# Gathering the sorted expert choices during the last experts instead of after them

**Profiler page.** One profiled execution on the slowest core, in us unless ns is written; L12 is line 12 of the kernel. 1 busy time (PEld: TensorE's weight loads), 2 busy tenths in 40 slices (PEclk: granted clock), 3 DMA queues, 4 the chain that ended last, 5 costly groups with the idle time before them and its releaser, 6 DMA issues. The chain is left out here.

```text
span 1502.5 us, 18793 instructions
## 1 busy us (share of the span) xinstructions
PE 1416.3 (94%) x6452; PEld 984.0 (65%) x6452; DVE 890.9 (59%) x1670; ACT 680.8 (45%) x1040; POOL 319.2 (21%) x200
## 2 busy tenths in 40 slices
PE   7999999999997998999989999999999999999955
PEld 5577777667775587844457777666766766766622
DVE  3123555545564476368856766766766766666428
ACT  3234445545555351120046566556566565565300
POOL 1000000000000000000014434434434434434153
PEclk9999999999999999799999999999999999999978
DMA  9411211213203636422259999999999999999366
GB/s 307 151 57 57 84 57 58 84 50 119 85 29 72 209 112 218 143 110 109 88 190 333 363 366 361 350 359 359 356 362 355 351 354 351 351 357 340 139 255 260
DMA packets 103983, 327.14 MB, mean 218 GB/s; under 512 B 15792, under 2 KB 55280, under 8 KB 79344
## 3 DMA queue, kind: packets, MB, share of 16 engines
q1 hardware_dynamic: 79568, 269.37, 50.4%
q0 software_dynamic: 22848, 56.66, 10.4%
q10 hardware_dynamic: 1504, 0.30, 0.1%
HBM read 313.69 MB, written 37.75 MB: 234 GB/s over the span
## 5 line engine op out<-in xcount | busy, mean ns | idle before, releaser
L1302 DVE TENSOR_TENSOR halves<-floats,halves 128x4096 fp32r<-128x4096 f32 x64 | 283.2, 4425 | 152.5 <-ACT halves L952 152.5
L697 POOL DMA_INDIRECT y_rows<-floats,small x64 | 202.8, 3169 | 377.6 <-ACT floats L986 358.3
L1931 PE MATMUL bank<-floats,floats 128*128 128x512 f32 x512 | 233.8, 599 | 6.7 <-issue 2.3
L1907 PE MATMUL bank<-halves,halves 128*128 128x512 f32 x512 | 231.9, 453 | 3.1 <-DVE halves L1404 1.7
L952 ACT ACTIVATE halves<-floats 128x4096 fp32r<-128x4096 f32 x64 | 231.7, 3621 | 0.0
L1568 PE MATMUL bank<-halves,halves 128*128 128x512 f32 (+3 forms) x552 | 206.2, 374 | 4.0 <-DVE halves L1059 1.7
L1909 PE MATMUL bank<-halves,halves 128*128 128x512 f32 x512 | 202.0, 394 | 0.0
L1570 PE MATMUL bank<-halves,halves 128*128 128x512 f32 (+3 forms) x552 | 201.7, 365 | 0.0
L1569 PE MATMUL bank<-halves,halves 128*128 128x512 f32 (+3 forms) x552 | 201.3, 365 | 0.0
L1908 PE MATMUL bank<-halves,halves 128*128 128x512 f32 x512 | 199.6, 390 | 0.0
L1931 PEld LDWEIGHTS bank<-floats,floats 128*128 128x128 f32 x512 | 92.2, 190 | 104.2 <-issue 97.6
(11 more groups left out here) (253 smaller groups left out, 1937.2 us busy)
## 6 DMA issues: line engine op xcount, KB each, us to landing
floats<-in_exp_w_gate_dram SPq DMA_DIRECT2D x64, 1024.0 KB, 7.9
floats<-in_exp_w_up_dram SPq DMA_DIRECT2D x64, 1024.0 KB, 16.1
floats<-in_exp_w_down_dram SPq DMA_DIRECT2D x64, 1024.0 KB, 16.6
floats<-in_w_in_dram SPq DMA_DIRECT2D x24, 1024.0 KB, 5.5
floats<-in_nsa_w_k_dram SPq DMA_DIRECT2D x4, 1024.0 KB, 13.5
floats<-in_nsa_w_v_dram SPq DMA_DIRECT2D x4, 1024.0 KB, 9.9
gate_rows<-floats POOLq DMA_DIRECT2D x16, 256.0 KB, 3.6
floats<-gate_rows SPq DMA_DIRECT2D x4, 1024.0 KB, 24.2
```

Source lines behind the costliest of these rows:

```text
L697: pool.indirect_dma_start(y_dram, bass.IndirectOffsetOnAxis(ap=idyr[0:CAP, r:r + 1], axis=0), y[0:CAP, r % 2, :], None, bounds_check=last_ ...
L1302: dve.tensor_tensor(gu_lower(r), gu_raw(r), gu_upper(r), ALU.subtract).then_inc(e_lower, 1)
L1907: mm(dst, xgh[:, r % 2, k, :], wh[:, :, k, :], start=(k == 0), stop=False)
L1931: last = mm(bank[5 + half][:, :], hT[:, r % 2, k, :], dn[:, k, 512 * half:512 * half + 512], start=(k == 0), stop=(k == NF - 1))
```

**Starting point.**

| what | us |
|---|---|
| median of three runs (lowest, highest) | 1498.86 (1498.26, 1503.97) |
| the profiled execution: its own time | 1504.23 |
| the profiled execution: span of the trace | 1502.5 |
| TensorE busy in the span | 1416.3 (94%) |
| VectorE busy | 890.9 (59%) |
| ScalarE busy | 680.8 (45%) |
| GpSimd busy | 319.2 (21%) |
| all gathers from `y_rows` (L736), first start to last start | 1438.5 to 1479.5 |

**Reference program.**

```python
_, eidx = lax.top_k(jnp.where(exp_mask, biased, NEG), TOP_K)
...
def expert_block(args):
    tok, wb, e = args
    xb = x_pad[tok]
    h = jax.nn.silu(xb @ w_gate[e]) * (xb @ w_up[e])
    return (h @ w_down[e]) * wb[:, None].astype(xb.dtype)
...
y = jnp.zeros((T + 1, D), x.dtype).at[buf_tok].add(yb.reshape(P, D))[:T]
shared = (jax.nn.silu(xt @ sh_gate) * (xt @ sh_up)) @ sh_down
return (y + shared).reshape(B, S, D)
...
x = layer_norm(ALPHA * x + ffn + ple, ln2_g[i], ln2_b[i])
```

**Patch.** The gathers are ordered by choice, not by tile: `gather_choice(k)` gathers choice k of all four tiles. Each of the 32 blocks has its own place in SBUF (the weight buffers of experts that are done). In the path that runs here (no expert above 112 tokens) choices 7, 6 and 5 are gathered ahead of the scatters of experts 60, 61 and 62, choices 4 and 3 ahead of the scatter of expert 63, and 2, 1 and 0 behind it; each waits until the scatter of expert 63 - k has landed, and until its place is free. TensorE adds choices 7, 6 and 5 in eight banks, VectorE adds 4, 3, 2 and 1 to `acc`, TensorE then adds `acc` and choice 0 to the banks. The norm reads the banks directly and has one fused operation fewer. Ahead of the experts the last 448 rows of `y_rows` are written with zeros.

```diff
+PE_CHOICES, DVE_CHOICES = (7, 6, 5), (4, 3, 2, 1)
...
+        rows_at = [[40960 + D * i for i in range(NT)], [28672, 29696, 45056, 46080]]
+        rows_at += [[o + D * i for i in range(NT)] for o in
+                    (gu_upper_at[1], gu_upper_at[0], gu_at[3], gu_at[2], gu_at[1], gu_at[0])]
+
+        def last_rows(i, k):
+            return at(rows_at[k][i], D)
...
+            for r in range(NR):
+                pool.dma_start(y_dram[YROWS - CAP * (NR - r):YROWS - CAP * (NR - r - 1), :],
+                               xg[0:CAP, r, :]).then_inc(rows_zero, 16)
+            pool.wait_ge(rows_zero, 16 * NR)
...
+            def rows_but_the_last(b):
                 for r in range(NR):
                     gather(b, 0, r)
-                last = NEXP // NR - 1
-                with pool.Fori(0, last) as it:
+                with pool.Fori(0, NEXP // NR - 1) as it:
                     for r in range(NR):
                         gather(b, it + 1, r)
                         scatter(b, it, r)
+
+            def rows_landed(b, e):
+
+                for s in range(2):
+                    pool.wait_ge(scattered[s], 16 * (NEXP // 2 * b + (e - s) // 2 + 1))
...
+            def gather_choice(k):
+                for i in range(NT):
+                    pool.indirect_dma_start(
+                        last_rows(i, k), None, y_dram,
+                        bass.IndirectOffsetOnAxis(ap=dest[:, i, k:k + 1], axis=0),
+                        bounds_check=last_row, oob_is_err=False).then_inc(choice_in[k] if k else first_choice_in[i], 16)
+
+            rows_but_the_last(0)
             pool.wait_ge(cnt_ready, 1)
             most = pool.value_load(cnt[0:1, 0:1], min_val=0, max_val=T)
             with pool.If(most > CAP):
...
+            with pool.If(most < CAP + 1):
+
+                for r, choices in enumerate(([(7, 61)], [(6, 62)], [(5, 63)], [(4, 64), (3, 63)])):
+                    for k, ups in choices:
+                        pool.wait_ge(gu_done, ups)
+                        rows_landed(0, NEXP - 1 - k)
+                        gather_choice(k)
+                    scatter(0, NEXP // NR - 1, r)
+                pool.wait_ge(gu_done, NEXP)
+                for k in (2, 1, 0):
+                    rows_landed(0, NEXP - 1 - k)
+                    gather_choice(k)
+                pool.nop()
...
+            for k in DVE_CHOICES:
+                dve.wait_ge(choice_in[k], 16 * NT)
+                for i in range(NT):
+                    flink(dve.tensor_tensor(acc[:, i, :], acc[:, i, :], last_rows(i, k), ALU.add))
+                    if k == DVE_CHOICES[-1]:
+                        dve.nop().then_inc(rows_added, 1)
+            for i in range(NT):
+                total = [bank[2 * i + half][:, :] for half in range(2)]
                 dve.wait_ge(rows_summed, i + 1)
...
-                flink(dve.tensor_scalar(acc[:, i, :], acc[:, i, :], mv[:, 0:1], rstd, ALU.subtract, ALU.mult))
                 if i == 0:
                     dve.wait_ge(ln2_in, 32)
-                flink(dve.tensor_tensor(acc[:, i, :], acc[:, i, :], ln2[:, 0, :], ALU.mult))
-                dve.tensor_tensor(acc[:, i, :], acc[:, i, :], ln2[:, 1, :], ALU.add).then_inc(out_ready, 1)
+                for c in range(2):
+                    cols = slice(512 * c, 512 * c + 512)
+                    last = dve.scalar_tensor_tensor(acc[:, i, cols], total[c], mv[:, 0:1], ln2[:, 0, cols],
+                                                    ALU.subtract, ALU.mult)
+                flink(last)
+                dve.scalar_tensor_tensor(acc[:, i, :], acc[:, i, :], rstd, ln2[:, 1, :],
+                                         ALU.mult, ALU.add).then_inc(out_ready, 1)
...
+            for k in PE_CHOICES:
+                pe.wait_ge(choice_in[k], 16 * NT)
+                for i in range(NT):
+                    if k == PE_CHOICES[0] and i == 2:
+                        pe.wait_ge(y_out, 2 * turn(0, NEXP // NR - 1, NR - 1) + 2)
+                    add_to_total(i, last_rows(i, k), start=k == PE_CHOICES[0])
+            for i in range(NT):
+                pe.wait_ge(rows_added, i + 1)
+                add_to_total(i, acc[:, i, :])
+            for i in range(NT):
+                pe.wait_ge(first_choice_in[i], 16)
+                add_to_total(i, last_rows(i, 0), stop=True).then_inc(rows_summed, 1)
```

More of the change, by code:

```diff
@@ L211, in build @@
         dest = at(51712, 32).bitcast(U32).rearrange("p (i k) -> p i k", i=NT)
-        def last_rows(n):
-            return at(n * D, D) if n < NT * TOPK - 4 else at(40960 + (n - NT * TOPK + 4) * D, D)
+        rows_at = [[40960 + D * i for i in range(NT)], [28672, 29696, 45056, 46080]]
[3 more added lines that the diff above has]
+            return at(rows_at[k][i], D)
         def rt(n, w=256):
@@ L327, in build @@
             "cnt_ready", "hot_ready", "hot_used", "idx_done", "idx_used"))
-        xg_zero = sem("xg_zero")
+        xg_zero, rows_zero = sem("xg_zero"), sem("rows_zero")
         pool_turn = sem("pool_turn")
@@ L339, in build @@
                              "ht_out", "y_done", "y_out"))
[L340 to L343, removed]
+        rows_summed, rows_added = sem("rows_summed"), sem("rows_added")
+        choice_in = [None] + [sem(f"choice_in{k}") for k in range(1, TOPK)]
+        first_choice_in = [sem(f"first_choice_in{i}") for i in range(NT)]
         out_ready, stored = sem("out_ready"), sem("stored")
@@ L700, in scatter @@
                     bounds_check=last_row, oob_is_err=False).then_inc(scattered[r % 2], 16)
-            def expert_rows(b):
+            def rows_but_the_last(b):
                 for r in range(NR):
                     gather(b, 0, r)
-                last = NEXP // NR - 1
-                with pool.Fori(0, last) as it:
+                with pool.Fori(0, NEXP // NR - 1) as it:
                     for r in range(NR):
@@ L709, in expert_rows @@
                         scatter(b, it, r)
-                for r in range(NR):
[L711 to L715, removed]
+            def rows_landed(b, e):
+                for s in range(2):
+                    pool.wait_ge(scattered[s], 16 * (NEXP // 2 * b + (e - s) // 2 + 1))
+            def expert_rows(b):
+                rows_but_the_last(b)
+                for r in range(NR):
+                    scatter(b, NEXP // NR - 1, r)
+                rows_landed(b, NEXP - 1)
+            def gather_choice(k):
[5 more added lines that the diff above has]
+            rows_but_the_last(0)
             pool.wait_ge(cnt_ready, 1)
@@ L718, in _ @@
             with pool.If(most > CAP):
+                for r in range(NR):
+                    scatter(0, NEXP // NR - 1, r)
+                rows_landed(0, NEXP - 1)
                 expert_rows(1)
@@ L728, in _ @@
                     pool.nop()
+                for k in range(TOPK - 1, -1, -1):
+                    gather_choice(k)
                 pool.nop()
[L731 to L739, removed]
+            with pool.If(most < CAP + 1):
[4 more added lines that the diff above has]
+                        gather_choice(k)
+                    scatter(0, NEXP // NR - 1, r)
+                pool.wait_ge(gu_done, NEXP)
+                for k in (2, 1, 0):
+                    rows_landed(0, NEXP - 1 - k)
+                    gather_choice(k)
+                pool.nop()
         @block.scalar
@@ L1520, in flink @@
                 dve.wait_ge(final, links_f[0])
+            for k in DVE_CHOICES:
[4 more added lines that the diff above has]
+                        dve.nop().then_inc(rows_added, 1)
             for i in range(NT):
+                total = [bank[2 * i + half][:, :] for half in range(2)]
                 dve.wait_ge(rows_summed, i + 1)
[L1524 to L1532, removed]
                 for c in range(2):
-                    last = dve.bn_stats(stats[:, c, :], acc[:, i, 512 * c:512 * c + 512])
+                    last = dve.bn_stats(stats[:, c, :], total[c])
                 flink(last)
@@ L1975, in _, with add_to_total @@
                 pe.nop()
-            for i in range(NT):
[L1978 to L1986, removed]
+            def add_to_total(i, rows, start=False, stop=False):
+                for half in range(2):
+                    last = mm(bank[2 * i + half][:, :], ident, rows[:, 512 * half:512 * half + 512],
+                              start=start, stop=stop)
+                return last
+            for k in PE_CHOICES:
[4 more added lines that the diff above has]
+                    add_to_total(i, last_rows(i, k), start=k == PE_CHOICES[0])
+            for i in range(NT):
+                pe.wait_ge(rows_added, i + 1)
[3 more added lines that the diff above has]
+                add_to_total(i, last_rows(i, 0), stop=True).then_inc(rows_summed, 1)
 _INS = ["x", "p", "w_in", "nsa_pe_k", "nsa_w1_k", "nsa_w2_k", "nsa_pe_v", "nsa_w1_v", "nsa_w2_v", "swa_sinks",
```

**Outcome.** The edit saved 0.93% of the run time.

| | before | changed |
|---|---|---|
| median us, eight runs each (lowest to highest) | 1502.84 (1498.26 to 1513.40) | 1490.62 (1483.31 to 1493.03) |
| ratio (95% interval) | | 0.9907 (0.9879 to 0.9936) |
| profiled execution: its own time, span | 1504.23, 1502.5 | 1489.06, 1487.3 |
| start of the down product of expert 62 | 1419.25 | 1420.42 |
| from there to the end of the span | 83.3 | 66.9 |

The change made the kernel 0.93% faster (0.64 to 1.21%). The last two rows of the table place the difference: until the down product of expert 62 the changed kernel was 1.2 us behind (1.1 of it already at 588 us, ahead of anything that the change touches), and behind it 16.4 us ahead.

A forecast was written before the change was run, and what follows sets the result against it. The tail was taken to be bound by 32 serial gathers; with twelve or more moved early, first total 1466 + norms 19 + store 3 = 1488 us, 14 before 1502.5. Predicted 1485.5 us, range 1480 to 1492.

The forecast's parts named there:

- What bounds the end before: Behind the experts: 32 gathers, one in 1.32 us, then three adds of 1.25 us, norm and store until 1502.5 us.
- What stays behind the last products: Tail: expert 63's scatter out near 1437 us, choice 1 in near 1455, choice 0 and VectorE's adds done near 1460.
- TensorE's sums: Tail: 1.8 us per tile and choice, twelve early ones fit before 1455, five more give the first total at about 1466.
- The norms in series: VectorE at the end: four norms of 4.8 us (5.5 less about 0.7 by fusing), 19 us; the store adds 3.
- The zeros at the front: Before the experts: four writes of zeros, hidden because GpSimd sat idle 36.6 us before its first gather.
- The sum: End of the span: 1466 + 19 + 3 = 1488 us, 14 us before 1502.5.
- The way to the other side: Last experts: gathers issued at 3.17 us hold back the last scatters, about 1508 us; chance of slower 0.03.
- The smaller risk: Tail: TensorE at 1.2 GHz for the sums, after waiting for VectorE, costing about 5 us.

The follow-up runs named there:

- only twelve early gathers: Against the changed kernel, choices 4 and 3 gathered behind the scatter of expert 63 instead of ahead of it; one run, 1500.47 us.

**Why the prediction was right.**

The main cause of the outcome: 20 of the 32 gathers moved into times when GpSimd was idle between the last scatters, and VectorE's adds moved ahead with them. In the profiles the time from the down product of expert 62 to the end of the span fell from 83.3 to 66.9 us, 16.4 us. The last gather went out 34.1 us after the start of that product instead of 60.2. Neither half does it: with all gathers put back behind the last scatter, and everything else as changed, that time was 91.3 us and the kernel slower than before (ratio 1.0081, 1.0048 to 1.0113); with the early gathers but the old tile-by-tile sums it was 77.3 us (ratio 0.9985, 0.9957 to 1.0012, no difference that can be told). Together, and with the fused norm, they gave 0.9907 (0.9879 to 0.9936). The fused norm is a third part: with the norm alone put back in its old form a tile took 1.33 us more, 5.3 us in four, and the time was 74.0 us. So of the 16.4 us early gathers alone bring 6.0, adding by choice on top of them 3.3 to 5.1 (74.0 us, of which 1.7 were TensorE's sums at a low clock), and the fused norm 5.3. Each of these is of one profiled execution; the medians of the two kernels are 12.2 us apart.

The steps of the prediction, in turn:

- **What bounds the end before.** It said: 32 gathers in a row at 1.32 us, then the last tile's adds, norm and store. The rate is right: a gather goes out every 1.30 us in the profile before, with all gathers put back behind the last scatter, and in the changed kernel. What it left out is TensorE's sum of the last tile: in the profile before the end hangs on the gather issued at 1470.14 us, the first of the last tile, which landed 8.0 us later; TensorE then summed from 1478.28 to 1488.80, and VectorE's part began at 1488.84. The seven gathers behind it landed while TensorE and VectorE were at work. The forecast did not suffer, since it took 1502.5 us as measured.
- **What stays behind the last products.** It put the last scatter near 1437 us, choice 1 landed near 1455 and choice 0 near 1460, VectorE's adds done near 1460. Measured: the scatter at 1437.78, the last gather of choice 1 issued at 1448.50, landed 6.0 us later, the last add done at 1459.98. The estimate of one issue period per gather, and 6 to 8 us to landing, was enough, since GpSimd did not wait once it had sent out the scatter of expert 62.
- **TensorE's sums.** It gave 1.8 us for each tile and choice, early ones hidden, and the first complete total at 1466. Measured 1464.85: the early 48 records took 20.87 us from 1433.37 on and were done at 1454.24, and the granted clock stayed at 1.00. What the prediction took over from the kernel, and no run changed, is that TensorE adds `acc` of all four tiles before choice 0 of the first: VectorE stood idle for 4.88 us (1459.98 to 1464.85) for that total. Choice 0 of the first tile had landed at 1455.9 (issued at 1449.80, 6.1 us to landing), as TensorE began. With each tile's two additions together the first total would come at 1455.96 + 2 x 1.77 = 1459.5, so up to 4.9 us more were to be had, an estimate from these rows.
- **The norms in series.** It said 4 x 4.8 us and 3 for the store. Measured 4.83 a tile, and 3.0 from the last operation to the end of the span. That these four are now in series is the price of summing by choice. With the norm put back in its form of three operations over the 1024 columns, instead of two, a tile took 6.16 us and the time from the down product of expert 62 to the end 74.0 us. So fusing is worth 1.33 us a tile on rows in the banks, where the prediction had 0.7; its 4.8 was right all the same, as it started from the old norm on rows in SBUF (5.5 us).
- **The zeros at the front.** It called them hidden in 36.6 us of idle GpSimd. From the memset's end to the first gather of the experts it took 36.6 us before and 36.5 after (716.27 to 752.82). They cost nothing.
- **The sum.** End of the span at 1488 us, measured 1487.3. The predicted time of 1485.5 us is 13.4 us under the earlier median of 1498.86, close to the 14 of the sum; the prediction does not show this last step. In absolute terms it is 5.1 us too low, the measured time still inside the range; eight executions of the kernel before had a median 4.0 us above that of the first three. Measured beside the changed kernel, the kernel before had a median of 1502.84, and the changed one 1490.62; in relative terms 0.9911 was forecast, 0.9907 measured.
- **The way to the other side.** Its main risk was that gathers among the last experts are issued as slowly as the loop's scatters (3.17 us on average); the 1508 us that it gave for this case is not worked out. It came true for one gather of the twenty: 3.75 us, while VectorE split the weights of expert 63 (4.42 us, two inputs). The next scatter, of expert 60, went out at 1410.21 instead of 1405.72, and TensorE did not wait for it. The smaller risk, TensorE's last sums at 1.2 GHz for some 5 us, did not come in the profile of the changed kernel (granted clock 1.00 over 1456 to 1465), which is luck: the first total took 1.4 to 2.3 us longer for it in the other three kernels that sum by choice (10.3 to 11.2 us instead of 8.9).

What the prediction did not have: a scatter sent out among early gathers lands later. The one of expert 61 took 8.9 us from issue to landing, and 9.3 to 9.5 in the other three kernels with early gathers, beside 4.4 in the kernel before and 4.3 with all gathers last. Whether this is the place behind the gathers in GpSimd's one queue or the load on the transfer engines is not shown. VectorE waited 3.94 us for it before the columns of expert 63 could be written, and TensorE stood idle 2.21 us ahead of its last product:

```profile
1425.85 0.15 DVE L1474 CAST small<-small 128x1 uint32<-128x1 f32 x1 [3.94 <-DMA y_rows<-floats,small]
...
1426.45 3.70 PE L1964 MATMUL bank<-floats,floats 128*128 128x512 f32 x8 [2.21 <-DVE floats L1495]
...
1430.19 1.26 ACT L1017 ACTIVATE floats<-bank,small 128x512 f32<-128x512 f32 x2 [4.87 <-PE bank L1964]
```

In the kernel before TensorE had waited 1.22 us at this place, for ScalarE. The extra microsecond cost nothing that shows in the changed kernel, because the scatter of expert 63 stood behind eight gathers anyway: ScalarE had its rows in SBUF at 1431.45 (L1017), and it went out at 1437.78.

**What to carry to other kernels.**

When a tail is a row of transfers issued one after the other, look for idle time of the issuing engine ahead of it, and for an order of the data that lets some transfers be complete early; here the sorted choices gave it. Then check that the consumer can use early data: issue and consumption had to move together, and consumption by choice with the fused norm but late gathers added 8.0 us to the time behind the down product of expert 62, early gathers with the old consumption took 6.0 off it, all together 16.4. What a new order puts in series at the very end, here four norms, is worth fusing, since every tile pays in full: 5.3 of the 16.4 us came from that.

**What the runs showed of the hardware.**

**TensorE's clock is not the same from execution to execution after the same idle time.** At 619 us every kernel here has the same wait of 2.47 us ahead of the same transposes, in code that the change doesn't touch. Timeline of TensorE in the changed kernel, then in the kernel with all gathers last:

```profile
620.04 1.94 PE L1804 MATMUL bank<-small,floats 128*128 128x128 f32 x8 [2.47 <-ACT floats L954]
621.77 10.34 PE L1809 MATMUL bank<-floats,floats 128*128 128x64 f32 x48
```

```profile
619.15 1.06 PE L1800 MATMUL bank<-small,floats 128*128 128x128 f32 x8 [2.47 <-ACT floats L950]
620.05 5.47 PE L1805 MATMUL bank<-floats,floats 128*128 128x64 f32 x48
```

The 48 products take 10.34 us in one and 5.47 in the other, at granted clocks of 0.50 (1.2 GHz) over 620 to 640 and of 1.00 (2.4 GHz) over 620 to 640. By the first full-width product of the next stage the first is 9.0 us behind (637.97 beside 628.97); 0.9 was there before, so the clock cost 8.1. The profiles of the kernel before, of the one with only twelve early gathers and of the one with the old norm show the low clock there, that of the early gathers with old sums the high one. The mean granted clock of every execution points the same way: of 18 of the kernel before, the seven at 0.984 and 0.985 took 1494.1 to 1496.5 us, the eleven at 0.976 to 0.981 took 1499.0 to 1508.8. So the clock goes with some 8 us of the spread of its times; that it fell at 620 us in each of them is known of the profiled executions only. The same happened behind the experts: idle times of 3.42 and of 1.89 us ahead of a product were followed by granted clocks of 0.56 and 0.52, one of 2.64 us by 0.63, and others of 2.21, 2.87 and 1.73 us by 1.00 (the clock over the 3 us from there on, or over the product itself). The Trainium skill, "TensorE: Matmul & The Clock Gate", section "What's actually happening", says that the array is throttled by default and that activity releases it, and that the number of products that run at the low clock at a kernel's start varies from run to run. These traces show such a variation in the middle of a kernel: 8.1 us or nothing after the same 2.47 us of idle.

**A long VectorE operation with two inputs holds up an indirect transfer's issue, short ones do not.** The gather started at 1406.16 took 3.75 us and ended at 1409.91, 0.87 us after the 4.42 us operation L1333 (1404.62 to 1409.04). In the three other kernels with early gathers the one gather beside that operation took 3.72, 4.00 and 4.99 us and ended 0.86 or 0.87 us after it. Beside VectorE's adds of 1.24 us, also with two inputs in SBUF, the gathers took 0.99, two of them 1.39 and 1.85. The Trainium skill, "GPSIMD Engine Reference", section "Key points", says that GpSimd shares its SBUF interfaces with VectorE, with contention when VectorE has two SBUF inputs; the long operation agrees with it (3.75 us beside 0.99), and with the short adds the trace shows little of it.

**The gathers' issue and the transfer engines keep the same pace.** 128 rows of 4 KB went out every 1.30 us, which is 524,288 bytes / 1.30 us = 403 GB/s, with the transfer engines' share at 0.97 to 1.01 over 1430 to 1450 of the changed kernel (where the profile counts 375 to 385 GB/s of all transfers). Which of the two sets the 1.30 us was not tried.
